# Own block's mask on VectorE instead of TensorE, and norm sums and tokens' norms in another order

## The edit

Three parts. First, TensorE's product for the norm sums stands two groups of passes later, inside the last input part (k = 7) instead of ahead of it. Second, `own_norm` for rtok stands ahead of two weight splits on VectorE instead of behind them, and ScalarE copies out the first transposed keys ahead of its wait for rtok. Third, the mask of the own block is no longer added to z as a product of the identity with a matrix of -1e30; VectorE multiplies the first 128 columns of sp with a matrix of zeros and ones (keep), and takes the maximum of sn's with its complement (drop), ahead of the scan. Two roundings for the old mask's operands fall away, and drop is made instead.

```diff
--- before.py
+++ after.py
...
@@ -142,7 +141,7 @@
     c = np.zeros((P, C_ALL), np.float32)
     s, t = np.arange(P)[:, None], np.arange(P)[None, :]
     c[:, C_IDENT:C_IDENT + P] = s == t
-    c[:, C_NEGM:C_NEGM + P] = NEG * (t <= s)
+    c[:, C_KEEP:C_KEEP + P] = t > s
     for lev in range(LEVELS):
         m = P >> (lev + 1)
         inside = (s // (2 * m) == t // (2 * m)) & (s % (2 * m) >= m) & (t % (2 * m) < m)
@@ -200,7 +199,7 @@
         sp, sn = ([at(f"{n}{i}", o + 8 * i, [P, T]) for i in range(2)] for n, o in (("sp", 152), ("sn", 156)))
         aT = [at(f"aT{i}", 211 + 4 * i, [P, 8, P]) for i in range(2)]
         qb_hi, qb_lo = at("qb_hi", 202, [P, SB_HEADS, P], F32R), at("qb_lo", 207, [P, SB_HEADS, P], F32R)
-        ident_r, negm_r = at("ident_r", 206, [P, P], F32R), at("negm_r", 206.5, [P, P], F32R)
+        drop = at("drop", 206.5, [P, P])
 
         yaT_hi, yaT_lo = at("yaT_hi", 184, [P, 4, P], F32R), at("yaT_lo", 186, [P, 4, P], F32R)
         ybT_hi, ybT_lo = at("ybT_hi", 207, [P, 4, P], F32R), at("ybT_lo", 209, [P, 4, P], F32R)
...
@@ -425,19 +424,22 @@
                             pe.wait_ge(sem["x_first_lo" if first else "x_lo"], k + 1)
                         for h in range(3):
                             forget(h, k, n, slice(half, half + 1) if k < 2 else slice(0, 2))
-                if k == 6:
-                    pe.wait_ge(sem["rounded"], 1)
-                    pe.wait_ge(sem["sq_hi"], 1)
-                    pe.wait_ge(sem["sq_lo"], 1)
-                    for n, half in enumerate((SQ_hi, SQ_lo)):
-                        for c in range(2):
-                            mm = pe.matmul(ps[:, 6 + c, :], ones_r[:], half[:, c * HALF:(c + 1) * HALF], start=n == 0, stop=n == 1,
-                                           skip_group_check=True)
-                    mm.then_inc(sem["norm0_pe"], 1)
+            def token_sums():
+                pe.wait_ge(sem["rounded"], 1)
+                pe.wait_ge(sem["sq_hi"], 1)
+                pe.wait_ge(sem["sq_lo"], 1)
+                for n, half in enumerate((SQ_hi, SQ_lo)):
+                    for c in range(2):
+                        mm = pe.matmul(ps[:, 6 + c, :], ones_r[:], half[:, c * HALF:(c + 1) * HALF], start=n == 0, stop=n == 1,
+                                       skip_group_check=True)
+                mm.then_inc(sem["norm0_pe"], 1)
+
             pe.wait_ge(sem["x_hi"], KT)
             pe.wait_ge(sem["x_lo"], KT)
             for h in range(3):
                 for n in range(3):
+                    if h == 0 and n == 2:
+                        token_sums()
                     mm = forget(h, KT - 1, n)
                 tick(mm, f"f{h}")
 
@@ -527,15 +529,12 @@
                 if h == 0:
                     pe.wait_ge(sem["kdT_done"], HEADS)
                     pe.wait_ge(sem["qb_ready"], 2)
-                    pe.wait_ge(sem["rounded"], 3)
                 else:
                     pe.wait_ge(sem["sn_made"], h)
                 for c in range(2):
                     cols = slice(c * HALF, (c + 1) * HALF)
                     pe.matmul(ps[:, c, :], qb_hi[:, h, :], Kb[h % 2][:, cols], start=True, stop=False, skip_group_check=True)
-                    mm = pe.matmul(ps[:, c, :], qb_lo[:, h, :], Kb[h % 2][:, cols], start=False, stop=(c == 1), skip_group_check=True)
-                    if c == 0:
-                        pe.matmul(ps[:, 0, 0:P], ident_r[:], negm_r[:], start=False, stop=True, skip_group_check=True)
+                    mm = pe.matmul(ps[:, c, :], qb_lo[:, h, :], Kb[h % 2][:, cols], start=False, stop=True, skip_group_check=True)
                 mm.then_inc(sem["z_pe"], 1)
 
             def turn_a(h):
@@ -962,10 +961,8 @@
             link(dve.reciprocal(lb[:, 3], lb[:, 0]))
             link(dve.tensor_tensor(lb[:, 0], lb[:, 1], lb[:, 3], ALU.mult))
             link(dve.tensor_tensor(lb[:, 1], lb[:, 2], lb[:, 3], ALU.mult))
-            dve.wait_ge(sem["ident_in"], 16)
-            dve.tensor_copy(ident_r[:], ident[:]).then_inc(sem["rounded"], 1)
-            dve.wait_ge(sem["negm_in"], 16)
-            dve.tensor_copy(negm_r[:], negm[:]).then_inc(sem["rounded"], 1)
+            dve.wait_ge(sem["keep_in"], 16)
+            dve.tensor_scalar(drop[:], keep[:], -1.0, 1.0, ALU.mult, ALU.add).then_inc(sem["drop_made"], 1)
 
 
             def gate_out(h):
@@ -1010,11 +1007,6 @@
             decay(0)
             decay(1)
             gate_out(3)
-            decayed_key(0)
-            decayed_key(1)
-            split_lo(U_V + 1)
-            split_lo(U_QB)
-
             def own_norm(to, of, at_, n):
 
                 dve.wait_ge(sem["ident_in"], 16)
@@ -1022,7 +1014,12 @@
                 link(dve.tensor_tensor(d, of[:].rearrange("p (t i) -> p t i", i=P), ident[:].unsqueeze(1).broadcast_to([P, n, P]), ALU.mult))
                 return dve.tensor_reduce(to, d, AX_X, ALU.add)
 
+            decayed_key(0)
+            decayed_key(1)
             own_norm(rtok, R, diag, T // P).then_inc(sem["rtok_ready"], 1)
+            split_lo(U_V + 1)
+            split_lo(U_QB)
+
             gate_and_key(2)
             gate_and_key(3)
             decay(2)
@@ -1065,10 +1062,17 @@
             def weights(h):
 
                 s, n = sp[h % 2], sn[h % 2]
+
+                dve.wait_ge(sem["drop_made"], 1)
+                dve.wait_ge(sem["sp_made"], h + 1)
+                dve.tensor_tensor(sp[h % 2][:, 0:P], sp[h % 2][:, 0:P], keep[:], ALU.mult).then_inc(sem["sp_masked"], 1)
                 dve.wait_ge(sem["sn_made"], h + 1)
+                dve.tensor_tensor(sn[h % 2][:, 0:P], sn[h % 2][:, 0:P], drop[:], ALU.max).then_inc(sem["sn_masked"], 1)
+                dve.wait_ge(sem["sn_masked"], h + 1)
                 dve.tensor_tensor_scan(n[:, 0:T - 1], n[:, 0:T - 1], ones[:, 0:1].broadcast_to([P, T - 1]), 1.0,
                                        ALU.mult, ALU.mult).then_inc(sem["prod_done"], 1)
                 dve.wait_ge(sem["prod_done"], h + 1)
+                dve.wait_ge(sem["sp_masked"], h + 1)
                 dve.tensor_tensor(s[:, 1:T], s[:, 1:T], n[:, 0:T - 1], ALU.mult).then_inc(sem["a_done"], 1)
 
             keys_out(0)
...
@@ -1526,8 +1530,8 @@
             split_hi(U_V + 1)
             split_hi(U_QB)
             act.preload_act_table_set(LOG_EXP)
+            turned_keys(0)
             act.wait_ge(sem["rtok_ready"], 1)
-            turned_keys(0)
             sb_values(0)
             turned_keys(1)
             gate_log(2)
```

More of the change, by code:

```diff
@@ L43 @@
 EPS = 1e-6
-NEG = -1e30
 TINY = 2.0 ** -64
@@ L117 @@
 V_ALL = 48
-C_IDENT, C_NEGM, C_MASK = 0, 128, 256
+C_IDENT, C_KEEP, C_MASK = 0, 128, 256
 C_ALL = C_MASK + LEVELS * P
@@ L123 @@
 SEMS = """
-vec_in ident_in negm_in mask_in xa0_in xa1_in x0_in x1_in x2_in x3_in x4_in x5_in f0_in f1_in f2_in f3_in f4_in f5_in
+vec_in ident_in keep_in mask_in xa0_in xa1_in x0_in x1_in x2_in x3_in x4_in x5_in f0_in f1_in f2_in f3_in f4_in f5_in
 raw0_in raw1_in raw2_in raw3_in raw4_in raw5_in raw6_in raw7_in raw8_in raw9_in raw10_in xown_in gfin_in
@@ L131 @@
 m_hi m_lo m_sq m_sum_pe rm_ready rmem_ready
-kn_made kb_hi kb_ready z_pe sp_made sn_made prod_done a_done aT_pe aT_evac av_pe ybT_hi ybT_lo km_left
+kn_made kb_hi kb_ready z_pe sp_made sn_made drop_made sp_masked sn_masked prod_done a_done aT_pe aT_evac av_pe ybT_hi ybT_lo km_left
 merged mT_pe mT_hi mT_lo x1_made x1T_pe x1T_hi x1T_lo ssq_made sum_made r_norm
@@ L230, in build @@
         hT_lo = [at(f"hT_lo{i}", 150 + i, [P, 2, P], F32R) for i in range(2)]
-        ident, ones, negm = (at(n, 192 + 0.5 * i, [P, P]) for i, n in enumerate(("ident", "ones", "negm")))
+        ident, ones, keep = (at(n, 192 + 0.5 * i, [P, P]) for i, n in enumerate(("ident", "ones", "keep")))
         vec = at("vec", 193.5, [P, V_ALL])
@@ L1480, in _ @@
             split_hi(U_V)
-            for name, c0, dst, w in (("ident_in", C_IDENT, ident[:], P), ("negm_in", C_NEGM, negm[:], P),
+            for name, c0, dst, w in (("ident_in", C_IDENT, ident[:], P), ("keep_in", C_KEEP, keep[:], P),
                                      ("mask_in", C_MASK, mask[:].rearrange("p a b -> p (a b)"), LEVELS * P)):
```

## The program it belongs to

```python
def rms_norm(x, gain):
    xf = x.astype(jnp.float32)
    y = xf * lax.rsqrt(jnp.mean(xf * xf, axis=-1, keepdims=True) + EPS)
    return (y * gain.astype(jnp.float32)).astype(x.dtype)

def stick_breaking_mixer(q, k, v):
    ...
    def block(args):
        q_blk, blk = args
        z = jnp.einsum('bhqd,bhkd->bhqk', q_blk, kh) * scale
        q_pos = blk * SB_BLOCK + jnp.arange(SB_BLOCK)
        causal = key_pos[None, :] < q_pos[:, None]
        log_rest = jnp.where(causal, jax.nn.log_sigmoid(-z), 0.0)
        between = lax.cumsum(log_rest, axis=3, reverse=True) - log_rest
        log_a = jax.nn.log_sigmoid(z) + between
        a = jnp.where(causal, jnp.exp(log_a), 0.0)
        return jnp.einsum('bhqk,bhkd->bhqd', a, vh)
```

## Baseline

| | before |
|---|---|
| time, median of 3 runs | 466.83 us (466.73 to 466.95) |
| the profiled execution, span of its slowest core (core 4) | 466.4 us |
| spans of all cores | 463.6 to 466.4 us |
| granted TensorE clock, mean of a core | 0.996 to 0.999 |
| TensorE, VectorE, ScalarE busy | 98%, 72%, 62% of the span |
| TensorE busy in 38 to 45, 62 to 70, 155 to 165 us | 6.81 of 7, 7.66 of 8, 9.91 of 10 us |
| TensorE busy in 118 to 155 and 165 to 234 us | all of it |
| value products of heads 2 and 3 start (`values(1)`) | 161.49 us |
| transposes of heads 6, 7 start (`turn_a`) | 190.80, 194.44 us |
| the products of `weights(6)`, `weights(7)` start on VectorE | 188.71, 192.39 us (1.22 us each) |

### Profiler output for the unedited kernel

How to read it: one execution, slowest core, us unless ns; L and a number is a source line. 1 busy time by engine, 2 the same in 40 slices (tenths; PEclk the granted TensorE clock), 3 DMA queues, 4 the chain that set the end, 5 groups by cost and what they waited for, 6 DMA issues and landing times.

```text
span 466.4 us, 5970 instructions; the slowest of 8 cores (463.6 to 466.4 us)
## 1 busy us (share of the span) xinstructions
PE 455.2 (98%) x2338; PEld 380.2 (82%) x2338; DVE 336.6 (72%) x337; ACT 291.0 (62%) x314; POOL 0.2 (0%) x4
## 2 busy tenths in 40 slices
PE   7899999999999999999999999999999999999995
PEld 3787878888888888888888999888888788888884
DVE  3698987540597886763635789798955799998973
ACT  3878665152655638553535887777655888777654
POOL 0000000000000000000000000000000000000000
PEclk9999999999999999999999999999999999999999
DMA  8926041222042050424226999999995779999921
GB/s 216 326 91 229 4 129 61 82 103 79 11 170 90 1 180 18 164 96 177 90 91 201 311 332 344 344 339 330 341 337 195 264 203 324 339 344 341 339 94 46
DMA packets 14684, 90.66 MB, mean 194 GB/s; under 512 B 1728, under 2 KB 2240, under 8 KB 4672
## 3 DMA queue, kind: packets, MB, share of 16 engines
q1 hardware_dynamic: 13648, 88.35, 56.3%
q10 hardware_dynamic: 1008, 1.93, 1.3%
HBM read 89.74 MB, written 0.52 MB: 194 GB/s over the span
## 4 chain that ended last, share of the span: by engine, by line
PE 81%; DVE 7%; DMA 4%; ACT 3%; issue 2%; SPq 1%; ACTq 0%; DVEq 0%
PE ps L380 51%; PE ps L367 13%; PE ps L855 6%; DMA x_raw<-first 4%; PE ps L560 2%; PE ps L673 1%; PE ps L609 1%; PE ps L549 1%; DVE SQ L928 1%; PE ps L393 1%; DVE sn L1069 1%; DVE W_lo L899 1%; PE ps L535 1%; PE ps L799 1%; PE ps L780 1%
## 5 line engine op out<-in xcount | busy, mean ns | idle before, releaser
L899 DVE TENSOR_TENSOR W_lo<-raw,W_hi 128x2048 fp32r<-128x2048 f32 x77 | 174.8, 2287 | 48.8 <-ACT W_hi L1408 48.7
L1408 ACT ACTIVATE W_hi<-raw 128x2048 fp32r<-128x2048 f32 x77 | 146.5, 1916 | 42.2 <-PE ps L380 29.5
L380 PE MATMUL ps<-W_hi,X_hi 128*128 128x512 f32 x172 | 68.8, 400 | 0.0
L380 PE MATMUL ps<-W_hi,X_lo 128*128 128x512 f32 x172 | 67.2, 391 | 0.0
L380 PE MATMUL ps<-W_lo,X_hi 128*128 128x512 f32 x172 | 67.0, 389 | 0.0
L380 PEld LDWEIGHTS ps<-W_hi,X_lo 128*128 128x128 f32 x172 | 32.3, 188 | 7.1
L380 PEld LDWEIGHTS ps<-W_lo,X_hi 128*128 128x128 f32 x172 | 32.4, 188 | 6.3
L380 PEld LDWEIGHTS ps<-W_hi,X_hi 128*128 128x128 f32 x172 | 32.3, 188 | 6.3 <-issue 0.2
L380 PE MATMUL ps<-W_hi,x2T_hi 128*128 128x512 f32 x88 | 35.2, 400 | 0.0
L380 PE MATMUL ps<-W_hi,x2T_lo 128*128 128x512 f32 x88 | 34.5, 392 | 0.0
L380 PE MATMUL ps<-W_lo,x2T_hi 128*128 128x512 f32 x88 | 34.3, 390 | 0.0
(11 more groups left out here) (255 smaller groups left out, 876.0 us busy)
## 6 DMA issues: line engine op xcount, KB each, us to landing
raw<-weights SPq DMA_DIRECT2D x78, 1024.0 KB, 12.0
x_raw<-first SPq DMA_DIRECT2D x2, 1024.0 KB, 17.2
x_raw<-first SPq DMA_DIRECT2D x4, 256.0 KB, 7.9
x_raw<-first SPq DMA_DIRECT2D x2, 512.0 KB, 11.6
F_raw<-first SPq DMA_DIRECT2D x1, 576.0 KB, 16.6
X<-x_own ACTq DMA_DIRECT2D x1, 512.0 KB, 9.7
gfin<-g_final_rows ACTq DMA_DIRECT2D x1, 512.0 KB, 9.7
F_raw<-first SPq DMA_DIRECT2D x1, 448.0 KB, 20.0
```

Source lines behind the costliest of these rows:

```text
L380: mm = pe.matmul(bank, a(kx + k), w, start=(first and k == 0 and n == 0), stop=(last and k == 3 and n == 2), skip_group_check=True)
L899: dve.tensor_tensor(W_lo[s][:], raw[RAW_SLOT[u]][:], W_hi[s][:].bitcast(F32), ALU.subtract).then_inc(sem["w_lo"], 1)
L1408: return act.activation(dst, src, func, **kw)
```

## Measured

The edit hardly moved the run time (+0.27%).

| | before | after |
|---|---|---|
| time, median | 466.73 us (465.84 to 466.95, 7 runs) | 467.81 us (467.22 to 468.39, 7 runs) |
| ratio | | 1.0027, 95% interval 1.0017 to 1.0037 |
| the profiled execution: time, span of its slowest core | 468.21, 466.4 us (core 4) | 467.96, 465.9 us (core 2) |
| spans of all cores in it | 463.6 to 466.4 us | 463.8 to 465.9 us |
| TensorE, VectorE, ScalarE busy | 98%, 72%, 62% | 98%, 73%, 63% |

The change costs about 1.1 to 1.3 us. The two profiled spans alone would say the opposite (466.4 to 465.9 us); one execution each can't carry a difference of a quarter of a per cent, since the slowest core of before started its value projection at 54.19 us, 2.5 us behind the median core.

A forecast was written before the change was run, and what follows sets the result against it. TensorE was taken to set the time, VectorE and ScalarE following with small slack. Gains of 0.7 us (reorderings) and 1.0 us (masks), together 1.7, against 2.2 us of waits gave +0.5 us: 467.3 us, range 465.9 to 468.7.

The forecast's parts named there:

- Price of the mask on TensorE: In the attention scores, a mask product costs TensorE 0.12 us; taking out eight of them was to give 1.0 us.
- Price on VectorE: Ahead of the scan, two 128-column products and one more wait cost about 0.5 us a head, 1.0 for two heads.
- How much of it reaches TensorE: Waits that VectorE's masks pass on to TensorE in the attention stage: 2.2 us in all, 0.5 for vanished mask savings included.
- lost mask savings: Time saved on TensorE by dropped masks that vanishes in the new waits: 0.5 us of the 2.2.
- Heads 2 and 3: kn, Kb, weight split and aT follow one another and value products start on aT: the whole 1.0 us arrives.
- Heads 0 and 1: Ahead of the scores load, about 0.4 of 1.0 us passes the slack of 0.65; masks saved until then stop counting.
- heads 6 and 7: With about 0.8 us of slack, these heads were to pass on 0.3 us to TensorE.
- The slack of 0.8 us: Room that heads 6 and 7 were said to have before VectorE's added time delays TensorE: about 0.8 us.
- The reorderings' gain: At the norm sums and second key transposes, TensorE's waits go: 0.7 us won, restarts included.
- two waits and their restarts: Norm sums waiting 0.19 us for SQ_lo, second key transposes 0.34 us for kdtok; 0.7 us with restarts.
- The way to the other side: If a head costs VectorE only 0.3 us, the waits shrink to about 0.8 us and the kernel takes 465.9 us.

## Review

### Why the prediction's direction was right and its size too small

The prediction was 467.3 us, +0.5, with 465.9 to 468.7 as its range and most of the chance (0.57) within 0.2%. Measured: 467.81 us against 466.73, +1.1, ratio 1.0027 (1.0017 to 1.0037). That is inside the range and slower by a little more than 0.2%, an outcome that had a chance of 0.28.

**The main cause.** The mask's two VectorE operations stand in series ahead of each head's scan, and VectorE had less slack there than they take. With the mask left out altogether TensorE reached the last level scores, which stand behind the attention stage, 2.34 us earlier than in the changed kernel; with the mask on TensorE it was 0.92 us later than without one. So 0.92 us of TensorE were given for 2.34 us of waits: 1.42 us net. The kernel before with only the mask moved to VectorE gave a ratio of 1.0023 (1.0007 to 1.0039), and the changed kernel with each mask done twice 1.0122 (1.0100 to 1.0144).

**Price of the mask on TensorE: right.** Predicted 1.0 us for eight, measured 0.92; a score unit went from 1.03 to 0.91 us.

**Price on VectorE: right.** Predicted 0.5 us a head, measured 0.52 (1.13 against 0.61 us from qT to the scan). One mask starts 0.20 us behind the one ahead of it where it needs nothing of it (146.42, 146.62). The Trainium skill, "Vector Engine (DVE) Microarchitecture Reference", section 5.2, has 1.0417 ns a column and about 75 ns an instruction; for 128 columns that is 0.21 us by estimate, and this case's trace agrees with 0.20 and 0.21. A mask that needs the result ahead of it starts 0.31 us behind it (147.08, 147.39 with the masks doubled). The Trainium skill, "VectorE: DVE Perf Modes", section "The DRAIN you can't avoid", says of its own series of copies that a semaphore behind each costs nothing extra; in this case the waited step costs 0.1 us more, and the measurement decides.

**How much of it reaches TensorE: nearly right.** By the prediction the waits were 2.2 us, lost mask savings among them; measured 2.34. Heads 2 and 3 handed on 1.06 us (predicted 1.0) along kn, Kb, the weight split and aT. Heads 0 and 1 handed on 0.56 (predicted 0.4 and the masks saved until then). Heads 4 to 7 handed on 0.72, 0.28 of it up to head 6's transposes and the rest behind them, where I had 0.3 for heads 6 and 7 beside their lost savings. The slack of 0.8 us that I gave these two was misread: it took the transposes to start at 190.80 and 194.44 us. In the timeline of the kernel before (core 4) they start at 190.64 and 194.28, and their weight loads earlier still:

```profile
188.71 1.22 DVE L1072 TENSOR_TENSOR sp<-sp,sn 128x1023 f32<-128x1023 f32 x1
190.41 1.03 PEld L549 LDWEIGHTS ps<-ident,sp 128*128 128x128 f32 x8
192.39 1.23 DVE L1072 TENSOR_TENSOR sp<-sp,sn 128x1023 f32<-128x1023 f32 x1
194.06 1.02 PEld L549 LDWEIGHTS ps<-ident,sp 128*128 128x128 f32 x8
```

From the end of each product to the load it is 0.48 and 0.44 us, so that by estimate 0.5 to 0.6 of 1.0 us gets through.

**The reorderings' gain: the term that was mis-sized.** I took 0.7 us off, two waits and their restarts, as read on core 4 of the profile before. The time is that of the slowest core, and a core whose input comes late can have neither wait. Core 5 before had neither: it started the value projection at 52.66 us, reached the second key transposes 14.42 us behind that, as all cores of the changed kernel do within 0.03 us, and ended at 464.27. Core 2 of the changed kernel, its slowest, started at 52.67 and ended at 465.92. From the same start the changed kernel took 1.65 us longer, 1.45 of them up to the last level scores (179.80 against 178.35 us), which is the mask's net price and no gain beside it. Of the other seven cores before, five had waited 0.65 to 1.04 us ahead of the norm sums, and all seven 0.5 at the key transposes. Cores with early input now start the projection at 50.7 to 50.8 us instead of 51.3 to 51.7, and the kernel's time shows none of that.

With the two reorderings alone, on a chip of lower clock, the same shows core by core: six cores took 0.3 to 1.2 us less than before, and the two slowest, which start the projection last (54 us) and in the old orders waited at neither place, 0.1 and 0.2 us more. One core does not fit: core 4 of the profile before, from which I took the gain, was the latest of all (54.19 us) and had both waits. How often a late core has the waits was not measured. In sum, the measured +1.1 us is the mask's 1.4 less some 0.3, where I had 1.2 less 0.7; the 0.3 is the difference that is left and was not measured by itself.

Over the executions the median core went from 463.75 us (nine timings of before) to 464.2 us (seven of the changed kernel), +0.45, while the slowest core went from 464.3 to 465.8, +1.5. These are from two chips, on which the kernel before took 466.25 and 466.73 us, so that some 0.5 us of the second difference can be the chip. The forecast of +0.5 is the change of the median core; the time follows the slowest.

**A part that works against the other.** The norm sums moved alone gave a ratio of 1.0019 (1.0006 to 1.0032), 0.7 us more. They delay the norms, and the key transposes, which wait for the tokens' norms, come 0.42 us later on the median core and 0.9 later than on a core that had no wait before (15.31 against 14.42 us behind the projection's start). In the changed kernel the tokens' norms stand ahead of the weight splits and are done at 60.60 us, ahead of the copy at 64.53 that waited for them, so that the delay is hidden. The two reorderings together gave 0.9982 (0.9968 to 0.9996) on the chip of lower clock.

**The way to the other side** (a head costs VectorE only 0.3 us) didn't come: it was 0.52.

### What to carry to other kernels

An operation that saves time on a saturated engine pays only if the engine that takes it over has slack at that very place: count the series behind which the saturated engine will stand, here 0.5 us a head against 0.12, measure the slack up to the weight load and not up to the matmul, and follow it through the orders of the other engines to the place where it comes back. A gain read on one core of a profile counts for the time only if the slowest core has it: waits that level out a difference in arrival can be there on the early cores alone. And two reorderings along one chain are to be priced one by one too, since one of them may only be worth having with the other.

### What the hardware showed that I had not expected

The list of TensorE's waits understates them. In the changed kernel it names 1.3 and 0.2 us in the attention stage (core 2), while the starts of the groups put the price at 2.34 us: a gap shorter than the modelled duration of the matmul ahead of it counts as busy. Core 2's transposes of head 7 show it: the timeline has 0.56 us of idle time for the weight load and none for the matmul:

```profile
193.56 0.86 PEld L548 LDWEIGHTS ps<-ident,sp 128*128 128x128 f32 x8 [0.56 <-DVE sp L1076]
193.56 1.10 PE L548 MATMUL ps<-ident,sp 128*128 128x128 f32 x8
```
